# Two streams of experts' weights in layer 1 instead of three, and the next block's rows turned before the hidden rows in both MoE layers

### What does this kernel compute?

```python
def hier_moe(h, w_group, b_group, w_router, b_router, w_gate, w_up, w_down):
    ...
    g_logits = (h @ w_group + b_group).astype(jnp.float32)
    grp = jnp.argmax(g_logits, axis=-1)
    ...
    top_v, top_i = lax.top_k(e_in, MOE_TOP_K)
    gates = p_grp * jax.nn.softmax(top_v, axis=-1)
    e_flat = (grp[:, None] * MOE_EXPERTS_PER_GROUP + top_i).reshape(-1)
    ...
    xb = h[buf_tok].reshape(n_blocks, MOE_BLOCK, d)

    def expert_block(args):
        xblk, e = args
        return (jax.nn.silu(xblk @ w_gate[e]) * (xblk @ w_up[e])) @ w_down[e]
    ...
    y_s = yb[dest] * gate_s[:, None].astype(h.dtype)
    return jnp.zeros_like(h).at[tok_s].add(y_s)
```

### What was edited?

`AHEAD` becomes a pair: three streams in layer 0, two in layer 1. In layer 1 the third stream's buffers, the loads into them, and the store and reload of the residual go; blocks are dealt modulo 2; the gather of rows still runs three blocks ahead, over two row buffers. In both layers TensorE turns the next block's rows ahead of its wait for the product of SiLU and up.

```diff
-AHEAD = 3
-MAXBLK = 26 * AHEAD
+
+AHEAD = (3, 2)
+MAXBLK = 78
...
-            def third_of(out, val):
+            def turn_of(out, val):
...
-                dve.tensor_scalar(out, val, 1.0 / 3, -1.0 / 3, ALU.mult, ALU.add)
+                dve.tensor_scalar(out, val, 1.0 / m, -(m - 1) / (2.0 * m), ALU.mult, ALU.add)
...
-                dve.scalar_tensor_tensor(out, out, -3.0, val, ALU.mult, ALU.add)
+                dve.scalar_tensor_tensor(out, out, -float(m), val, ALU.mult, ALU.add)
...
         def sync_experts_ahead(sp, L):
+            m = AHEAD[L]
             if L == 0:
                 sp.wait_ge(sig("ada_used"), KT * GROUPS)
-            for x in range(AHEAD):
+            for x in range(m):
...
                 for j, name in enumerate(names):
 
-                    sp.wait_ge(lk(f"{name}_loaded", L), 16 * i + 16 * AHEAD)
+                    sp.wait_ge(lk(f"{name}_loaded", L), 16 * i + 16 * m)
...
             with pe.Fori(0, n) as i:
-                for h in range(AHEAD):
-                    b = AHEAD * i + h
-                    loads = pe.value_load(tab[0:1, bass.ds(AHEAD * i + h, 1)], min_val=16, max_val=16 * E)
+                for h in range(m):
+                    b = m * i + h
+                    loads = pe.value_load(tab[0:1, bass.ds(m * i + h, 1)], min_val=16, max_val=16 * E)
...
                         last.then_inc(lk("gate_up", L), 1)
+                    turn_rows(16 * i + 16 * (1 + (h + 1) // m), (h + 1) % m)
                     pe.wait_ge(lk("hidden", L), b + 1)
                     for k in range(2):
                         last = pe.transpose(ps[4][:, P * k:P * k + P], act_t[:, k::2], ident)
                     last.then_inc(lk("hidden_turned", L), 1)
-                    turn_rows(16 * i + 16 * (1 + (h + 1) // AHEAD), (h + 1) % AHEAD)
...
             pool.wait_ge(sig("moe_tables"), L + 1)
-            for b in range(AHEAD):
-                gather(gidx[:, b:b + 1], b)
+            for b in range(3):
+                if b == m:
+                    pool.wait_ge(lk("rows_turned", L), 1)
+                gather(gidx[:, b:b + 1], b % m)
...
-                    pool.wait_ge(lk("rows_turned", L), b + 1)
+                    pool.wait_ge(lk("rows_turned", L), b + 4 - m)
                     pool.sem_inc(sig("steps"), 1)
-                    gather(gi[:, h:h + 1], h)
...
+                    gather(gi[:, h:h + 1], (h + 3) % m)
...
             weigh(g0 // 2)
-            dve.wait_ge(sig("residual_moved"), 32 * L + 32)
+            if AHEAD[L] == 3:
+                dve.wait_ge(sig("residual_moved"), 32 * L + 32)
...
                 sync_moe(sp, L)
+                if AHEAD[L] < 3:
+                    continue
                 sp.wait_ge(sig("tensor_ended_stage"), met(L, "experts"))
                 sp.dma_start(XT[:, :, lo(L):], kept[L]).then_inc(sig("residual_moved"), 16)
```

More of the change, by code:

```diff
@@ L173, in backbone @@
         sidx = sb("sidx", [P, NBT], I32)
-        gi = sb("gi", [P, AHEAD], I32)
-        si = sb("si", [P, AHEAD], I32)
+        gi = sb("gi", [P, max(AHEAD)], I32)
+        si = sb("si", [P, max(AHEAD)], I32)
         pend = sb("pend", [P, 4, 32])
@@ L1712, in vector_router @@
             uses, turn, late = (wk(1500 + 32 * i, 32) for i in range(3))
-            mine = [wk(1600 + 32 * i, 32) for i in range(AHEAD)]
-            ends = [wk(1700 + 32 * i, 32) for i in range(AHEAD)]
-            dve.tensor_scalar(uses, iota32, float(AHEAD), None, ALU.is_lt)
+            mine = [wk(1600 + 32 * i, 32) for i in range(m)]
+            ends = [wk(1700 + 32 * i, 32) for i in range(m)]
+            dve.tensor_scalar(uses, iota32, float(m), None, ALU.is_lt)
             dve.drain()
@@ L1724, in vector_router @@
             dve.drain()
-            third_of(turn, late)
-            for i in range(AHEAD):
+            turn_of(turn, late)
+            for i in range(m):
                 dve.scalar_tensor_tensor(mine[i], turn, float(i), nb, ALU.is_equal, ALU.mult)
             dve.drain()
-            for i in range(AHEAD):
+            for i in range(m):
                 dve.tensor_tensor_scan(ends[i], mine[i], mine[i], 0.0, ALU.add, ALU.bypass)
@@ L1735, in vector_router @@
             dve.tensor_tensor(rounds, ends[0][:, 31:32], ends[1][:, 31:32], ALU.max)
-            for i in range(AHEAD):
+            for i in range(m):
                 dve.scalar_tensor_tensor(mine[i], turn, float(i), ends[i], ALU.is_equal, ALU.mult)
             dve.drain()
-            dve.tensor_tensor(rounds, rounds, ends[2][:, 31:32], ALU.max)
+            if m == 3:
+                dve.tensor_tensor(rounds, rounds, ends[2][:, 31:32], ALU.max)
+                dve.tensor_tensor(mine[2], mine[2], nb, ALU.subtract)
+            else:
+                dve.tensor_tensor(mine[1], mine[1], nb, ALU.subtract)
+                dve.drain()
             dve.tensor_tensor(mine[0], mine[0], mine[1], ALU.add)
-            dve.tensor_tensor(mine[2], mine[2], nb, ALU.subtract)
             dve.drain()
-            dve.tensor_tensor(mine[0], mine[0], mine[2], ALU.add)
-            dve.drain()
-            dve.scalar_tensor_tensor(first, mine[0], float(AHEAD), turn, ALU.mult, ALU.add)
+            if m == 3:
+                dve.tensor_tensor(mine[0], mine[0], mine[2], ALU.add)
+                dve.drain()
+            dve.scalar_tensor_tensor(first, mine[0], float(m), turn, ALU.mult, ALU.add)
             dve.tensor_scalar(ends[0], uses, -1024.0, 1024.0, ALU.mult, ALU.add)
@@ L1748, in vector_router @@
             dve.tensor_tensor(late, ends[0], first, ALU.add)
-            dve.tensor_scalar(blk, blk, float(AHEAD), None, ALU.mult)
+            dve.tensor_scalar(blk, blk, float(m), None, ALU.mult)
             dve.drain()
@@ L1817, in vector_router @@
             dve.tensor_copy(tab[0:1, :], tf[0:1, :])
-            third_of(far_, nth(1))
+            turn_of(far_, nth(1))
             dve.tensor_scalar(last_, far_, 1.5, None, ALU.is_gt)
-            dve.tensor_scalar(lf[0:1, 5 * E:5 * E + 1], lf[0:1, 5 * E:5 * E + 1], -float(AHEAD), 1.0, ALU.add, ALU.max)
+            dve.tensor_scalar(lf[0:1, 5 * E:5 * E + 1], lf[0:1, 5 * E:5 * E + 1], -float(m), 1.0, ALU.add, ALU.max)
             for j in range(3):
@@ L1825, in vector_router @@
             dve.drain()
-            for j in range(3):
+            for j in range(3 if m == 3 else 0):
                 a0, a1, a2 = (PLACE[buf][j] for buf in range(3))
@@ L1851, in pairs @@
             e.wait_ge(sig("experts_listed"), L + 1)
-            return e.value_load(tab[0:1, NBT:NBT + 1], min_val=1, max_val=MAXBLK // AHEAD)
+            return e.value_load(tab[0:1, NBT:NBT + 1], min_val=1, max_val=MAXBLK // AHEAD[L])
         def lk(name, L):
@@ L1885, in sync_moe @@
         def sync_moe(sp, L):
+            m = AHEAD[L]
             sp.wait_ge(sig("experts_listed"), L + 1)
-            n = sp.value_load(listed[0:1, 5 * E:5 * E + 1], min_val=1, max_val=E - AHEAD)
+            n = sp.value_load(listed[0:1, 5 * E:5 * E + 1], min_val=1, max_val=E - m)
             with sp.Fori(0, n) as i:
-                at = lambda c, lo_, hi: sp.value_load(listed[0:1, bass.ds(i + (E * c + AHEAD), 1)], min_val=lo_,
+                at = lambda c, lo_, hi: sp.value_load(listed[0:1, bass.ds(i + (E * c + m), 1)], min_val=lo_,
                                                       max_val=hi)
@@ L1906, in sync_moe @@
             for name in names:
-                sp.wait_ge(lk(f"{name}_loaded", L), 16 * n + 16 * AHEAD)
+                sp.wait_ge(lk(f"{name}_loaded", L), 16 * n + 16 * m)
                 sp.sem_inc(sig("steps"), 1)
         def tensor_moe(pe, L):
+            m = AHEAD[L]
             n = pairs(pe, L)
@@ L1959, in scalar_moe @@
             with act.Fori(0, n) as i:
-                for h in range(AHEAD):
-                    b = AHEAD * i + h
-                    act.wait_ge(lk("gate_up", L), 2 * b + (2 * AHEAD + 1))
+                for h in range(m):
+                    b = m * i + h
+                    act.wait_ge(lk("gate_up", L), 2 * b + (2 * m + 1))
                     act.activation(act_t, ps[2][:, 0:256], ACT.Silu).then_inc(lk("silu", L), 1)
@@ L1965, in scalar_moe @@
                     act.activation(hid_t, ps[4][:, 0:256], ACT.Copy).then_inc(lk("hidden_out", L), 1)
-                    take(b + 1, (h + 1) % AHEAD)
+                    take(b + 1, (h + 1) % m)
         def vector_moe(dve, L):
+            m = AHEAD[L]
             n = pairs(dve, L)
-            dve.drain().then_inc(lk("output_copied", L), AHEAD)
+            dve.drain().then_inc(lk("output_copied", L), m)
             with dve.Fori(0, n) as i:
-                for h in range(AHEAD):
-                    b = AHEAD * i + h
+                for h in range(m):
+                    b = m * i + h
                     dve.wait_ge(lk("silu", L), b + 1)
-                    dve.wait_ge(lk("gate_up", L), 2 * b + (2 * AHEAD + 2))
+                    dve.wait_ge(lk("gate_up", L), 2 * b + (2 * m + 2))
```

(28 more changed lines are left out.)

### What did one profiled run look like?

The page is one execution under the profiler, slowest core; times in us unless marked ns, Lnnn a source line. Parts: engine busy times, 40 slices in busy tenths (PEclk is TensorE's granted clock), DMA queues, the critical chain, the costliest instruction groups (busy, mean ns, idle before and its releaser), DMA issues.

```text
span 2904.0 us, 33718 instructions
## 1 busy us (share of the span) xinstructions
PE 2567.9 (88%) x12387; PEld 1490.5 (51%) x12388; DVE 669.5 (23%) x1730; ACT 502.8 (17%) x1164; POOL 193.7 (7%) x231
## 2 busy tenths in 40 slices
PE   7989989899999997997899689889989969988785
PEld 3554455554444444444455347556668855544443
DVE  1334251552010013100001133442441130000002
ACT  3132200542000002110011032210330011100001
POOL 5000000000000000111111100000000001111110
PEclk9989999999999997999999889999999979999998
DMA  7201102112555445899999612111114489999951
GB/s 249 73 30 51 44 1 72 22 38 106 205 204 202 167 152 232 349 425 426 421 390 424 238 45 72 51 44 60 50 52 152 156 324 376 425 422 418 418 251 58
DMA packets 166761, 573.00 MB, mean 197 GB/s; under 512 B 24394, under 2 KB 131464, under 8 KB 136208
## 3 DMA queue, kind: packets, MB, share of 16 engines
q1 hardware_dynamic: 150960, 547.97, 48.7%
q0 software_dynamic: 14880, 20.68, 2.1%
q10 hardware_dynamic: 832, 3.15, 0.3%
HBM read 571.46 MB, written 25.43 MB: 206 GB/s over the span
## 4 chain that ended last, share of the span: by engine, by line
PE 64%; DMA 22%; DVE 6%; DVEq 2%; ACT 2%; issue 2%; ACTq 1%; POOL 1%; SPq 0%; POOLq 0%
DMA state<-in_moe_w_up_dram 21%; PE banks L1490 17%; PE banks L586 14%; PE banks L1930 7%; PE banks L588 4%; PE banks L1945 3%; PE banks L1537 3%; PE banks L675 2%; PE banks L1056 1%; PE banks L865 1%; PE banks L459 1%; PE banks L1397 1%; PE banks L843 1%; PE banks L1043 1%; PE banks L1408 1%
## 5 line engine op out<-in xcount | busy, mean ns | idle before, releaser
L1930 PE MATMUL banks<-state 128*64 128x256 f32 x4416 | 523.8, 391 | 59.6 <-DMA state<-in_moe_w_gate_dram 33.4
L1490 PE MATMUL banks<-state 128*128 128x512 f32 (+1 forms) x1536 | 499.5, 487 | 0.4 <-ACTq L358 0.4
L586 PE MATMUL banks<-state 128*128 128x512 f32 (+1 forms) x1216 | 448.3, 526 | 18.9 <-ACTq L358 7.8
L1930 PEld LDWEIGHTS banks<-state 128*64 128x64 f32 x4416 | 316.9, 135 | 286.5 <-issue 83.0
L1490 PEld LDWEIGHTS banks<-state 128*128 128x128 f32 x1536 | 290.5, 190 | 208.7 <-issue 188.9
L586 PEld LDWEIGHTS banks<-state 128*128 128x128 f32 x1216 | 233.3, 194 | 220.1 <-issue 193.6
L1945 PE MATMUL banks<-state,scr 128*64 128x512 f32 x1104 | 252.1, 598 | 9.4 <-ACT scr L1965 9.4
L1976 DVE TENSOR_TENSOR scr<-scr,banks 128x256 f32<-128x256 f32 x69 | 29.0, 421 | 526.0 <-PE banks L1930 526.0
L1945 PEld LDWEIGHTS banks<-state,scr 128*64 128x64 f32 x1104 | 77.6, 136 | 135.8 <-issue 114.4
L588 PE MATMUL banks<-state 128*128 128x256 f32 (+1 forms) x640 | 127.6, 359 | 0.0
L588 PEld LDWEIGHTS banks<-state 128*128 128x128 f32 x640 | 112.7, 190 | 16.1 <-issue 2.7
(11 more groups left out here) (328 smaller groups left out, 2258.1 us busy)
## 6 DMA issues: line engine op xcount, KB each, us to landing
state<-in_moe_w_gate_dram SPq DMA_DIRECT2D x60, 2048.0 KB, 15.0
state<-in_moe_w_up_dram SPq DMA_DIRECT2D x60, 2048.0 KB, 15.0
state<-in_moe_w_down_dram SPq DMA_DIRECT2D x60, 2048.0 KB, 15.2
state<-in_w_in_dram SPq DMA_DIRECT2D x76, 1024.0 KB, 5.2
state<-in_w_ada_dram SPq DMA_DIRECT2D x48, 1024.0 KB, 6.6
state<-in_w_branch_dram SPq DMA_DIRECT2D x32, 512.0 KB, 3.5
state<-in_w_out_dram SPq DMA_DIRECT2D x8, 1024.0 KB, 5.2
state<-moe_outputs POOLq DMA_DIRECT2D x6, 1024.0 KB, 8.9
```

What stands on the lines that cost most here:

```text
L586: last = pe.matmul(bank[:, t["t0"]:], w, hT[:, k, t["t0"]:], start=(k == 0), stop=(k == KT - 1))
L1490: last = pe.matmul(bank[:, t0:], slot(m, width, 256)[:, k, P * half:P * half + P], rhs, start=(k == 0), stop=(k == width - 1))
L1930: last = pe.matmul(ps[2 + j][BLK * q:BLK * q + BLK, 0:256], x, hidden_half(third(h, j), k, q), start=(k == 0), stop=(k == KT - 1))
```

### How fast was the old version?

| what | value |
|---|---|
| time, median of 3 | 2907.83 us (2906.53 to 2908.94) |
| profiled execution: its time, span | 2905.85 us, 2904.0 us |
| mean granted TensorE clock | 0.957 |
| PE busy in the span | 2567.9 us (88%) |
| DVE, ACT, POOL busy | 669.5, 502.8, 193.7 us |
| HBM read and written | 571.46 MB, 25.43 MB |
| loads of expert weights | 60 each of gate, up, down, 2048 KB |
| blocks of both layers | 69 |
| blocks of layer 1 | from 2396.20 to 2860.64 us |

### What did the forecast say?

The prediction took layer 1's experts to be bound by the DMA of their weights until the last up product; its terms, +15.4 - 12.4 - 3 + 1.5 = +1.5 us, gave 2908.5 us, between 2899 and 2916.

### Faster or slower?

Change in run time: -1.1%.

The kernel after the change took 2874.86 us (median of 4 runs, 2873.13 to 2876.72) against 2907.18 us before: ratio 0.9892, 95% interval 0.9875 to 0.9909, or some 32 us less. The forecast was 2908.5 us.

A forecast was written before the change was run, and what follows sets the result against it.

The forecast's parts named there:

- The DMA of weights sets the pace until the last up load: Layer 1's experts: one expert's three 2 MB weight tiles every 15.6 us, until the last expert's up product starts.
- The third expert can't be loaded ahead, which puts the last landing 15.4 us later: Layer 1: the third expert's load waits for block 0's buffers instead of running during the router; about +15.4 us.
- 29 experts are used, with a block each: Layer 1: 29 experts, one block each, the last with a full block and a few rows over.
- 32 blocks instead of 33, three behind the last load, which comes 15.4 us later: End of layer 1: streams of 15 and 14 experts make 16 rounds; three blocks behind the last load, not four: -12.4 us.
- Fewer loads beside the first gather, no residual to move: about -3 us: Layer 1: fewer loads beside the 5.5 us first gather and no residual store and reload, an estimated -3 us.
- The new order, the next block's rows turned ahead of the wait for VectorE, costs 1.5 us: Both layers: bared ScalarE copy costs about +0.05 us a block over 30 blocks paced by TensorE: +1.5 us.
- The other side: 30 blocks and 2884 us, if the second block belonged to another of the last experts: Layer 1: streams balance at 15 rounds, one block behind the last load, 25 us less; any faster outcome had chance 0.24.

### Why was the prediction wrong, and why the kernel got faster?

The main cause: the experts' stage of layer 1 ends at the landing of the last expert's up weights plus the blocks that TensorE still has to run, 12.4 us each. The change left the first where it was, 405.7 us after the first block, and cut the second from four blocks to two, 24.9 us. It did so by two things at once, of which only one is plain in the diff: it deals experts to two streams, and, because the router forces a block for as many first experts as there are streams, it no longer loads and runs expert 2, which no token of layer 1 had chosen. The lost early load of a third expert and the load that fell out cancel at the last landing; the two blocks are what is left.

The four combinations, the first of them in the old and in the new order of TensorE's work, the others in the new, from the traces (us from the first block's start to the last awaited up product, and from there to the end of the blocks) and the medians:

| layer 1 | experts loaded | to the last up | blocks behind it | to their end | time |
|---|---|---|---|---|---|
| three streams, expert 2 forced (before) | 29 | 405.75 | 4 | 58.7 | 2906.8 to 2907.8 |
| three streams, expert 2 forced, new order | 29 | 406.1 | 4 | 58.7 | 2906.8 |
| three streams, expert 2 dropped | 28 | 390.9 | 5 | 71.1 | 2904.4 |
| two streams, expert 2 forced | 29 | 419.9 | 3 | 46.3 | 2902.8 |
| two streams, expert 2 dropped (the change) | 28 | 405.7 | 2 | 33.8 | 2874.9 |

The blocks follow from the rounds. The last expert has 65 slots, one more than a block holds, so it needs two blocks in its own stream, and every other stream is padded beside them. With 29 experts it is the 29th: second of three in its round (four more blocks), or first of two (three more). With 28 it is the 28th: first of three (five more), or second of two (two more). So with three streams dropping the expert brings the last landing 14.8 us forward and adds a block behind it; with two it brings it 14.2 us forward and takes a block away. Two streams with expert 2 forced gave 4.0 us (interval 0.6 to 6.1), three streams without it 2.3 us (interval from 0.9 us slower to 4.9 faster); both together, 32.

Point by point:

- *The DMA of weights sets the pace until the last up load.* Held. In all traces the up products of the second half wait for their load, and follow each other every 15.4 us on average (14.8 to 16.0), with two streams as with three. So fewer loads beside each other did not quicken the stream. In layer 1 before, the steady stretch moved 403 GB/s on average with the DMA engines 96% busy. The Trainium skill, "DMA: Bandwidth & Descriptors", section "Specifications", gives 435 GB/s as the ceiling of the fabric. By it an expert's 6.29 MB take an estimated 14.5 us, a little under what the traces show.
- *The third expert can't be loaded ahead, which puts the last landing 15.4 us later.* Held in size: with two streams and the same 29 experts it was 14.1 us later (419.9 us after the first block instead of 405.75).
- *29 experts are used, with a block each.* This is the step that failed. 29 were loaded, but 28 are used; that the last of them has a full block and a little over was read rightly. From the count of loads I took the count of used experts, without asking which experts the router forces. The mask that forces them compares an expert's number with the number of streams, and the change makes that number two in layer 1. Forced back in the kernel with two streams, the unused expert cost 28.0 us (2902.8 instead of 2874.9). In the trace of before it shows as well: around the scatter of block 2 and one gather the software queue moved 0.05 MB, 12 slots at 4 KB, all of them the gather's.
- *32 blocks instead of 33, three behind the last load, which comes 15.4 us later.* Wrong in consequence: 30 blocks, two behind a last load that comes no later. The sum fits the kernel that the prediction described: with expert 2 forced back, two streams had 32 blocks with three behind the last load, and took 2902.8 us, inside the range of 2899 to 2916.
- *Fewer loads beside the first gather, no residual to move: about -3 us.* Right: 1.8 us at the first gather (8.8 us instead of 10.7 from the slot tables' product to the first turned rows) and 2.0 us at the last scatter, which landed in 2.1 us instead of 4.1. With two streams and expert 2 forced back both were the same, 8.8 and 2.1 us.
- *The new order, the next block's rows turned ahead of the wait for VectorE, costs 1.5 us.* It costs nothing that can be told: alone it gave 2906.80 us against 2906.77. The wait of 0.53 us for VectorE is gone, a wait of 0.47 us for ScalarE's copy has come, and the block takes 12.43 us both ways. The 1.5 us were an estimate of 0.05 us a block that the traces don't show.
- *The other side: 30 blocks and 2884 us, if the second block belonged to another of the last experts.* 30 blocks came, and a time 9 us below that one, but by another way: the last expert kept its two blocks, its place in the round moved because an expert ahead of it fell out, and two blocks follow the last load, not one. That the time came near this alternative is luck.

The terms add to 24.9 + 1.8 + 2.0 = 28.7 us; the medians differ by 32.3, with an interval of 26 to 36. In the two profiled executions the rest, some 4 us net, lies ahead of layer 1's experts. It doesn't lie in layer 0's experts, which took 476.1 us from the first block to the last in both, but in stages that the change doesn't touch: over the projections and the Hyena stage the granted clock was 0.98 instead of 0.92 for the same work. The kernel with two streams and expert 2 forced back runs the same work as the changed one up to layer 1's router, and yet took 750.7 us from the end of layer 0's experts to the first block of layer 1, where the changed one took 745.0. So a difference of this size stands between two executions without any change to the work; whether part of it comes with the change all the same was not settled (25 runs of the kernel before went from 2902.4 to 2911.0 us).

### What carries over to other kernels?

When a constant is made smaller, follow it to every place that compares with it: here the number of buffers also decided which work was done at all. Where blocks are dealt in rounds over streams, count the last rounds for the actual data, since one slot over a block (65 of 64) costs a whole round, two or three blocks, and where its expert falls decides how many run behind the last load; and price a combination of two changes as a combination, as two that gave some 2 and 4 us alone gave 32 together. The gain belongs to this routing: with other tokens, expert 2 may be used and the last expert may fall on another place in its round.

### What did the runs show that was not expected?

A wait of TensorE can be moved and not shortened: filling 0.53 us of waiting for VectorE with 0.6 us of transposes of the next block's rows bared 0.47 us of waiting for ScalarE's copy, and the block's period stayed at 12.43 us to the second decimal. The residual's reload was dear not by its own time but by what it stood beside: the last block's scatter landed in 4.1 us with it, a scatter from the same tile three blocks earlier in 2.1 us, and the last one without the reload in 2.1 us too. And one stretch of unchanged work, in layer 1's projections and Hyena stage, took 96 us at a mean granted clock of 0.92 in one execution and 92 us at 0.98 in another, a difference as large as the small effects studied here.
